# Six of eight heads ranked in the two prompt query stages, the last two between the dots of the next stage; transposes for the next half moved among the projections

### Which function is being tuned?

```python
def _peer(h, peer_wq, peer_sub_keys, peer_u, peer_v):
    n = h.shape[0]
    q = (h @ peer_wq).reshape(n, PEER_HEADS, 2, PEER_HALF)
    s = jnp.einsum('nhcd,hckd->nhck', q, peer_sub_keys).astype(jnp.float32)
    top_s, top_i = lax.top_k(s, PEER_TOPK)
    cand_s = (top_s[:, :, 0, :, None] + top_s[:, :, 1, None, :]).reshape(n, PEER_HEADS, -1)
    cand_i = (top_i[:, :, 0, :, None] * PEER_KEYS + top_i[:, :, 1, None, :]).reshape(n, PEER_HEADS, -1)
    best_s, best_pos = lax.top_k(cand_s, PEER_TOPK)
    experts = jnp.take_along_axis(cand_i, best_pos, axis=-1)
    g = jax.nn.softmax(best_s, axis=-1)
    act = jax.nn.gelu(jnp.einsum('nd,nhkd->nhk', h, peer_u[experts]).astype(jnp.float32))
    return jnp.einsum('nhk,nhkd->nd', (g * act).astype(peer_v.dtype), peer_v[experts])
```

### Which lines change?

In the query stage six heads (EARLY) of the half's first tile are ranked and named instead of eight. The scores of its heads 6 and 7 are stored to DRAM, loaded again and ranked, named and indexed between expert places of the next stages, at places 1 to 18 after the first place of the tile's pair; softmax and staging of the routes follow them there. The second tile's eight heads, which were already ranked between places, move to other places. In the first half's query stage the transposes of the next half's normed input and their copies move from the end of the stage to steps 12 to 15 of its 16 projections, and the waits for the scores' stores move behind the first weight loads of the next half. Small hunks of bookkeeping (semaphore names, counters) are cut, and context is shortened.

```diff
@@ -1906,14 +1906,17 @@
         s_out = [sem(f"s_out{i}") for i in range(NS_BUF)]
-        (sk_in, projected, q_copied, scored, s_copied, ranked, own_s, shifted, exped, routed) = (
-            sem(n) for n in ("sk_in", "projected", "q_copied", "scored", "s_copied", "ranked", "own", "shifted", "exped",
-                             "routed"))
+        sk_in, projected, q_copied, scored, s_copied, ranked, own_s = (
+            sem(n) for n in ("sk_in", "projected", "q_copied", "scored", "s_copied", "ranked", "own"))
         marked, named, pool_s = sem("marked"), sem("named"), sem("pool")
...
         ex = k.ex
+        EARLY = ex.EARLY
+        left = range(2 * EARLY, HC)
+        assert 2 * EARLY >= HC - NS_BUF
+        stores = [sum(1 + (i in left) for i in range(HC) if i % NS_BUF == b) for b in range(NS_BUF)]
         ex.plan(HOOKS, k.share["query"])
...
@@ -1923,14 +1926,17 @@
                 sp.wait_ge(s_copied, i + 1)
-                sp.dma_start(k.scores_dram[t0][:, i, :], s[:, i % NS_BUF, 1, :]).then_inc(s_out[i % NS_BUF], 16)
+                sp.dma_start(k.scores_dram[t0 + 1][:, i, :], s[:, i % NS_BUF, 1, :]).then_inc(s_out[i % NS_BUF], 16)
+                if i in left:
+                    sp.dma_start(k.scores_dram[t0][:, i, :], s[:, i % NS_BUF, 0, :]).then_inc(s_out[i % NS_BUF], 16)
...
                 store(i)
-            for i in range(NS_BUF):
-                sp.wait_ge(s_out[i], 16 * (HC // NS_BUF))
+            if not following:
+                for i in range(NS_BUF):
+                    sp.wait_ge(s_out[i], 16 * stores[i])
...
@@ -1939,8 +1945,8 @@
                 ex.pool(i)
-                if i >= 4 and i % 2 == 0:
-                    h = (i - 4) // 2
+                h = (i - 4) // 2
+                if i % 2 == 0 and 0 <= h < EARLY:
                     pool.wait_ge(marked, h + 1)
...
@@ -1979,11 +1985,10 @@
                     score(i - 1)
+                if ahead and 12 <= i < 12 + len(following.tiles):
+                    ahead.turn(i - 12)
             ex.pe(HC + 1)
             ex.pe(HC + 2)
-            if ahead:
-                for i in range(len(following.tiles)):
-                    ahead.turn(i)
...
@@ -2015,17 +2020,13 @@
                     ahead.scale(i - 9)
-            if ahead:
-                for i in range(len(following.tiles)):
-                    ahead.spread(i)
+                if ahead and 13 <= i < 13 + len(following.tiles):
+                    ahead.spread(i - 13)
             ex.act(HC + 1)
-            act.wait_ge(shifted, 1)
-            a.activation(k.best[:], k.best[:], ACT.Exp).then_inc(exped, 1)
             ex.act(HC + 2)
-            act.wait_ge(routed, 1)
-            act.wait_ge(named, PH)
-            ex.stage_routes(t0)
-            act.wait_ge(ex.staged, t0 + 1)
+            act.wait_ge(named, EARLY)
+            ex.index_rest(t0)
+            act.wait_ge(ex.rest_named, t0 // 2 + 1)
...
@@ -2039,8 +2040,8 @@
                         ahead.invert(n)
-                if i >= 2 and i % 2 == 0:
-                    h = i // 2 - 1
+                h = i // 2 - 1
+                if i % 2 == 0 and 0 <= h < EARLY:
                     dve.wait_ge(s_copied, 2 * h + 2)
...
@@ -2049,13 +2050,10 @@
                     dve.sem_inc(ranked, 1)
-                if i >= 3 and i % 2 == 1:
-                    h = (i - 3) // 2
+                h = (i - 3) // 2
+                if i % 2 == 1 and 0 <= h < EARLY:
                     rank_sums(v, own, k, h)
                     mark_places(v, own, k, hit[:, h % 2]).then_inc(marked, 1)
-            shift_best(v, own, k).then_inc(shifted, 1)
-            dve.wait_ge(exped, 1)
-            share_best(v, own, k).then_inc(routed, 1)
             ex.dve(HC + 2)
...
@@ -3343,10 +3343,11 @@
     FILL = 16
-    indexed = [0, 2, S]
-
-    def __init__(self, nc, k, ctx, looped):
-        self.nc, self.k, self.looped = nc, k, looped
+    EARLY = 6
+
+    def __init__(self, nc, k, ctx):
+        self.nc, self.k = nc, k
+        self.heads = [(t, h) for t in range(S) for h in range(0 if t % 2 else self.EARLY, PH)]
         before = [k.share[n] for n in ("norm", "conv", "ssd", "zgate", "bs", "kv", "qk", "cmp_prompt")]
...
@@ -3437,20 +3438,6 @@
             assert self.v_at[P * t] > last + self.NR + 8
-            if t + 1 in self.looped:
-                for h in range(PH):
-                    at = lambda step: self.rank_place(t, 9 * h + step)
-                    load = self.rank_place(t, h - 10) if h < 2 else self.rank_place(t, 9 * (h - 2) + 8)
-                    put("pool", load, lambda t=t, h=h: self.load_scores(t + 1, h))
-                    put("dve", at(1), lambda t=t, h=h: self.rank_scores(t + 1, h))
-                    put("dve", at(4), lambda t=t, h=h: rank_sums(self.nc.vector, self.own, self.k, h))
-                    put("dve", at(7), lambda t=t, h=h: self.name_head(h))
-                    put("act", at(9), lambda t=t, h=h: self.index_head(t + 1, h))
-                    assert at(9) < self.u_at[P * (t + 1) + TOPK * h]
-                put("dve", self.rank_place(t, 72), lambda t=t: self.shift_all())
-                put("act", self.rank_place(t, 73), lambda t=t: self.exp_best(t + 1))
-                put("dve", self.rank_place(t, 77), lambda t=t: self.share_all(t + 1))
-                put("act", self.rank_place(t, 84), lambda t=t: self.stage_routes(t + 1))
             end = self.v_at[P * t + self.ups(t) - 4]
...
@@ -3461,6 +3448,25 @@
                 put("pool", end + 48, lambda t=t: self.load_x1(t + 1))
+        for t in range(S):
+            heads = [h for tile, h in self.heads if tile == t]
+            for i, h in enumerate(heads):
+                at = lambda step: self.rank_place(t, i, step)
+                load = at(8 - 2 * (at(0) - self.rank_place(t, i - 1, 0))) if i >= 2 else (
+                    self.rank_place(t - 1, self.PH_LEFT - 2 + i, 8) if t % 2 else self.rank_place(t, 0, -1))
+                put("pool", load, lambda t=t, h=h: self.load_scores(t, h))
+                put("dve", at(1), lambda t=t, h=h: self.rank_scores(t, h))
+                put("dve", at(4), lambda t=t, h=h: rank_sums(self.nc.vector, self.own, self.k, h))
+                put("dve", at(7), lambda t=t, h=h: self.name_head(h))
+                put("act", at(13 if t < 2 else 9), lambda t=t, h=h: self.index_head(t, h))
+                assert at(13) + self.NR < self.u_at[P * t + TOPK * h]
+            end = self.rank_place(t, len(heads), 0)
+            put("dve", end, lambda: self.shift_all())
+            exp, share, stage = (6, 12, 18) if t < 2 else (1, 5, 12)
+            put("act", end + exp, lambda t=t: self.exp_best(t))
+            put("dve", end + share, lambda t=t: self.share_all(t))
+            put("act", end + stage, lambda t=t: self.stage_routes(t))
+            assert end + stage < (self.rank_place(t + 1, 0, 1) if t % 2 == 0 else self.u_at[P * t + P - 1])
         put("pool", 0, lambda: self.load_x1(0))
...
@@ -3479,11 +3485,13 @@
-    def rank_place(self, t, step):
-
-        if t == 0 and step >= 0:
-            return 20 + 30 * (step // 9) + step % 9
-        return self.u_at[P * t + 20 + step]
+    PH_LEFT = PH - EARLY
+
+    def rank_place(self, t, i, step):
+
+        if t == 1:
+            return 40 + 28 * i + step
+        return self.u_at[P * 2 * (t // 2)] + 1 + 9 * i + step + (36 if t == 3 else 0)
...
@@ -3585,11 +3593,13 @@
         tile, t = n // P, n % P
-        if kind == "u" and t == 0 and tile in self.indexed:
-            pool.wait_ge(self.first_named, self.indexed.index(tile) + 1)
-        if kind == "u" and tile in self.looped and t % TOPK == 0:
-            pool.wait_ge(self.head_indexed, PH * self.looped.index(tile) + t // TOPK + 1)
-        if kind == "u" and tile in self.indexed and t == TOPK:
+        if kind == "u" and t == 0 and tile % 2 == 0:
+            pool.wait_ge(self.first_named, tile // 2 + 1)
+        if kind == "u" and t == TOPK and tile in (0, 2):
+            pool.wait_ge(self.rest_named, tile // 2 + 1)
+        if kind == "u" and t % TOPK == 0 and (tile, t // TOPK) in self.heads:
+            pool.wait_ge(self.head_indexed, self.heads.index((tile, t // TOPK)) + 1)
+        if kind == "u" and t == TOPK and tile == S:
             pool.wait_ge(self.staged, tile + 1)
...
@@ -3614,10 +3624,10 @@
         k, pool = self.k, self.nc.gpsimd
-        count = self.looped.index(tile) * PH + h
+        count = self.heads.index((tile, h))
         if count >= 2:
             pool.wait_ge(self.ranked, count - 1)
-        pool.dma_start(self.s[:, count % 2], k.scores_dram[tile - 1][:, 2 * h:2 * h + 2, :]).then_inc(
+        pool.dma_start(self.s[:, count % 2], k.scores_dram[tile][:, 2 * h:2 * h + 2, :]).then_inc(
             self.s_in[count % 2], 16)
...
@@ -3712,19 +3722,25 @@
+    def index_rest(self, tile):
+
+        act, a, k = self.nc.scalar, self.nc.scalar, self.k
+        early = k.expert[:, 1:self.EARLY, :].rearrange("p h k -> p (h k)")
```

(20 more changed lines are left out.)

### What did one profiled run look like?

How to read it: one execution, slowest core, us unless ns; L and a number is a source line. 1 busy time by engine, 2 the same in 40 slices (tenths; PEclk the granted TensorE clock), 3 DMA queues, 4 the chain that set the end, 5 groups by cost and what they waited for, 6 DMA issues and landing times. The chain is left out here.

```text
span 2738.0 us, 31629 instructions
## 1 busy us (share of the span) xinstructions
PE 2031.0 (74%) x10995; PEld 1291.6 (47%) x10995; DVE 1458.0 (53%) x3506; ACT 674.4 (25%) x2035; POOL 1482.7 (54%) x1493
## 2 busy tenths in 40 slices
PE   8999989987977889989988945765267776655054
PEld 6788875656656656654444723332144443111011
DVE  3331013326897975457731568778686665106910
ACT  4441016312547320015531112321011110001000
POOL 1120000006456666567654777777877777557775
PEclk9999989988997999999999967877589997868566
DMA  5314355354896899899889979999999999999998
GB/s 181 108 63 138 134 194 201 138 173 157 307 343 193 308 396 394 336 340 344 329 322 397 346 251 376 411 399 344 393 349 412 411 410 385 401 396 402 409 409 321
DMA packets 209780, 843.32 MB, mean 308 GB/s; under 512 B 25752, under 2 KB 32728, under 8 KB 190104
## 3 DMA queue, kind: packets, MB, share of 16 engines
q0 software_dynamic: 170912, 644.95, 61.7%
q1 hardware_dynamic: 38712, 196.36, 19.3%
HBM read 821.80 MB, written 23.54 MB: 309 GB/s over the span
## 5 line engine op out<-in xcount | busy, mean ns | idle before, releaser
L3604 POOL DMA_INDIRECT e_ring<-in_peer_u,e_idx x523 | 623.0, 1191 | 299.5 <-DVE e_dot L3768 141.7
L3768 DVE CUSTOM_DVE_ANT_0 e_ring<-e_ring,e_h 128x1024 f32<-128x1024 f32 x523 | 632.6, 1245 | 66.9 <-PEq L1156 22.0
L3604 POOL DMA_INDIRECT e_ring<-in_peer_v,e_idxT x487 | 507.3, 1042 | 256.6 <-issue 135.2
L3671 PE MATMUL ps<-e_ring,e_wz 128*32 128x512 f32 x1948 | 324.5, 715 | 255.7 <-DMA e_ring<-in_peer_v,e_idxT 149.4
L3671 PEld LDWEIGHTS ps<-e_ring,e_wz 128*32 128x32 f32 x1948 | 67.6, 122 | 415.9 <-issue 407.4
L363 PE MATMUL ps<-hT_ahead,wb 128*128 128x320 f32 x384 | 110.6, 443 | 0.8 <-DMA wb<-in_weights 0.8
L363 PEld LDWEIGHTS ps<-hT_ahead,wb 128*128 128x128 f32 x384 | 72.9, 195 | 30.0 <-issue 2.8
L1815 POOL CAST ra_atf<-ra_at 128x32 f32<-128x32 uint32 x8 | 1.7, 213 | 150.5 <-DVE ra_hit L1808 150.5
L3812 DVE TENSOR_TENSOR e_x<-e_x,ps 128x512 f32<-128x512 f32 x10 | 6.4, 683 | 141.2 <-PE ps L3671 141.2
L1180 POOL MEMSET inda<- 128x256 f32 x1 | 0.3, 312 | 147.7 <-POOLq L4071 147.7
L3671 PE MATMUL ps<-ring_pair,e_wz 128*32 128x512 f32 x152 | 65.1, 743 | 17.8 <-DMA e_ring<-in_peer_v,e_idxT 11.3
(11 more groups left out here) (778 smaller groups left out, 4623.8 us busy)
## 6 DMA issues: line engine op xcount, KB each, us to landing
wb<-in_weights SPq DMA_DIRECT2D x65, 1024.0 KB, 7.5
e_ring<-in_weights SPq DMA_DIRECT2D x36, 1024.0 KB, 4.9
wb<-in_late_weights SPq DMA_DIRECT2D x6, 2048.0 KB, 11.4
room<-in_late_weights SPq DMA_DIRECT2D x6, 2048.0 KB, 15.9
h<-in_weights SPq DMA_DIRECT2D x10, 1024.0 KB, 8.6
xs<-in_weights SPq DMA_DIRECT2D x9, 1024.0 KB, 7.9
e_ring<-in_peer_u,e_idx POOLq DMA_INDIRECT x523, 8.9
e_ring<-in_peer_v,e_idxT POOLq DMA_INDIRECT x487, 10.6
```

The lines of the kernel that those rows point to most:

```text
L3604: nc.gpsimd.indirect_dma_start(out=self.room(place), out_offset=None, in_=k.peer_u if kind == "u" else k.peer_v, in_offset=off).then_inc(s ...
L3671: last = nc.tensor.matmul(k.ps[32 * b:32 * b + 32, self.SUMS + i, :], self.wz[:, at:at + 32], self.room(self.v_at[n])[:, 512 * i:512 * i + ...
L3768: v.tensor_tensor_reduce(uu, uu, self.h[:, tile % 2, :], 1.0, 0.0, ALU.mult, ALU.add, self.dot[:, tile % 2, t:t + 1]).then_inc(self.dotted, 1)
```

### How fast was the old version?

| | before |
|---|---|
| three runs, us | 2744.04 (median), 2735.39, 2754.60 |
| profiled execution, us | 2739.77 |
| its span in the trace, us | 2738.0 |
| TensorE busy | 2031.0 us, 74% |
| VectorE busy | 1458.0 us, 53% |
| ScalarE busy | 674.4 us, 25% |
| GpSimd busy | 1482.7 us, 54% |
| mean granted TensorE clock | 0.864 of full speed |

### What was expected?

The prediction took a chain at each query stage's end, ranking and naming the last heads while TensorE idles, as the bound. Its terms, -12 - 9 + 4 + 5 = -12 us, gave 2732 us, range 2712 to 2752.

### Did it help?

The edit cost 1.4% of the run time.

The changed kernel takes 2781.82 us (median of 10 runs, 2767.22 to 2800.71) against 2744.18 us before (10 runs, 2731.71 to 2754.60). The ratio is 1.0144, with a 95% interval of 1.0112 to 1.0176: slower by some 38 us. The profiled execution took 2780.51 us; its span is 2778.7 us.

A forecast was written before the change was run, and what follows sets the result against it.

The forecast's parts named there:

- The first tail: End of the first half's query stage: naming ends 14.4 us earlier with six heads; 12 us gained.
- That the weights might be late: After the first query stage: the next stage's weights may be a little late, so 12 us are counted, not 14.4.
- The second tail: End of the second half's query stage: TensorE's idle 30.7 us before the state stage should shrink by about 9 us.
- The two namings: Second query stage's tail: GpSimd's naming of two heads, about 4.7 us each, leaves the tail.
- the twelve gathers: Second query stage's tail: the 12 gathers GpSimd issues after head 5's naming stay there.
- The price in the convolution stage: Convolution stage after the first query stage: of about 19 us of moved VectorE work, 4 us are charged.
- a hole at the stage's head: Convolution stage, behind the old gap: part of the ranking fits where VectorE waits for the first projections.
- the 19 us forecast as work: Each stage following a query stage: ranking and naming two heads put about 19 us on VectorE.
- only about one head more: Convolution stage: only about one head more than before is ranked there.
- The price in the state stage: State stage after the second query stage: of about 19 us of moved VectorE work, 5 us are charged.
- the ring: State stage: DMA engines are already full (share 1.02), and the ring hides some lag of the dots.
- The other side that was named: Both following stages: VectorE limits, 38 us of ranking return nearly whole against 21 to 23 saved; about 2758 us, no separate chance.

### Why was the prediction wrong?

Forecast was 2732 us, 12 less than before, as the sum of two tails 12 and 9 us shorter and of 4 and 5 us paid in the stages behind them; measured were 2782 us, 38 more.

**The main cause of the slowdown** is where the ranking landed in the sample's state stage. The change put ten heads of ranking into that stage where six had been, and the first of them stood behind two dots with its scores not yet loaded. With tile 3's eight heads moved from 9 to 17 places apart, and nothing else, the kernel took 2768.8 us in place of 2781.8. With tile 2's first rank 6 places later as well, it took 2752.6 (ratio to before 1.0034, where it had been 1.0082 with the first edit alone). Together these two edits of place take the ratio from 1.0144 to 1.0034, some three quarters of the loss, and both kernels still move two heads out of each query stage.

**The first tail, forecast 12 us shorter:** 6.1. The last name came at 654.7 us instead of 673.8, 4.6 of these 19 us by an earlier start. But TensorE then waited 10.9 us for the next stage's weights, where before it had stood idle for 16.0 us, and its projections and scores, with the transposes among them, took 3.0 us longer. That the weights might be late was said; its price was put too low.

**The second tail, forecast 9 us shorter:** 15.6, from the first matmul of the query stage to that of the state stage. The two namings left the tail as forecast, but it was also forecast that the twelve gathers behind the sixth head's naming would stay in it, and not all did: seven of them were issued from 1610.5 us on, when the state stage was already being entered. So the loads of the old states, which TensorE waits for there, were issued 4.7 us after its last matmul instead of 24.5. They took longer to land (11.4 us until TensorE's first matmul, 6.2 before), and its idle time fell from 30.7 to 16.1 us.

**The price in the convolution stage, forecast 4 us:** 15.0. This term was mis-sized. The reasoning was that part of the ranking fits a hole at the stage's head, where VectorE waits for the first projections. The hole was not used: in VectorE's queue the first convolution stands ahead of the dots and ranks, so that it idled 27.6 us after its last query work and ranked afterwards. That left a stage in which VectorE is the limit: against before, its work grew by 12.9 us and the DMA share fell from 0.91 to 0.79. With tile 3's heads 17 places apart, and all eight heads back in the query stages, the convolution took 135.6 us against 149.2 with six, and VectorE had 108.3 us of work in it against 126.5. Two heads cost 18.2 us of VectorE there, nearly the 19 us forecast as work, and 13.6 us of time. That only about one head more would be ranked there was also short: in the traces the sums of one head are formed in the stage before (a second at its very end), and of three after.

**Not in the sum at all: the prompt's stages behind that convolution.** Those from state space to branch took 6.2 us more. With eight heads in the query stages they were still at 308.8 us, and at 299.6 once tile 1's heads were put back to their old places; 301.0 is the time before. The gate stage among them shows it best: 83.2 and 83.3 us in the two kernels with tile 1's old places, 88.2 to 89.0 in the six with the new. So tile 1's new places account for them, though the whole kernels' times don't separate the two. The 4.8 us more from kv to out, no more than such a stretch can differ between executions, stay open; no run isolates them.

**The price in the state stage, forecast 5 us:** 33.3, and 9.2 more in the mix stage. This is the step that failed most. The argument was that the DMA engines were already full there (share 1.02), so that the ring would hide a lag of the dots, and it counted two heads. It missed two things that stood in the diff. First, tile 3's heads, said to "move to other places", were laid by places and not by u rows any more, which halved their distance and drew two of them in from the mix stage. VectorE's work in the stage went from 159.3 to 195.0 us, and the gathers waited 40.1 us for dots, not 7.4. The ring didn't hide the lag: the DMA engines' share in the state stage fell from 0.97 to 0.94, in a window 40 us longer, and from 0.98 to 0.83 in the mix stage. Second, the dots stood in VectorE's queue behind a rank whose scores weren't there. VectorE stood 24.6 us, and with the rank 6 places later it did seven dots before its next long wait, not two. How the mix stage, with less work on VectorE, lost its 9.2 us isn't followed wait by wait; with tile 3's heads 17 places apart it took 84.2 us, as before (83.7).

**The other side that was named** (VectorE is the limit and the ranking comes back nearly whole, 2758 us, with little weight) was near what is left once the places of tiles 2 and 3 are mended: 2752.6 us with six heads in the query stages against 2753.4 with eight, both still some 0.3% above before (ratios 1.0034 and 1.0036). What the tails give back, the dots' stages take. The measured 2782 lay beyond it because of the places.

### What carries over to other kernels?

When work is moved out of a tail into an interleaved schedule, count it per stage before and after, in the units of the schedule, and the work that is moved along with it too; here the neighbours' new spacing alone cost 13 us of the 38. An item that waits for a load must not stand at the head of an in-order queue; put it behind work that is ready and behind the stage's own first wait, and look at the landing of the load, not its issue. Moving an engine's work out of a tail into a stage where that engine is the limit is worth only the difference of two prices: here, at the first query stage, 7 us gained against 14 paid.

### What did the runs show that wasn't expected?

The TensorE clock follows the loss. In the state stage the same 608 matmuls were busy for 124.1 us at a mean granted clock of 0.79 before, and for 143.1 us at 0.71 after; the means are mixtures of the two levels, 2.4 and 1.2 GHz. The lower mean goes with more idle time of TensorE, which waited 29.7 us for VectorE's updates after, and 11.8 before. Whether the lower level made the stage longer too, or only filled time in which TensorE would have waited, wasn't isolated.

A load of 128 KB issued by GpSimd took 17.4 us to land behind twelve gathers and beside eight loads of 512 KB, 6.7 us when issued 8.4 us later in the changed kernel, and 5.3 us with tile 2's heads ranked 6 places later. Issued early or late, it was there at about the same time: VectorE's rank starts at 1640, 1638 and 1640 us.
